# One decoder layer in float32: SBUF convolution tiles, a second product snapshot and separate PSUM banks in the ConvFFN's up projection

### What does this kernel compute?

```python
x1 = x + gt1 * _merge(conv_o, o, lp)
h2 = _rmsnorm(x1, lp['norm2']) * (1 + sc2) + sh2
u = jnp.dot(h2, lp['w_up'])                      # 2048 -> 2 * 5632
u_hist = ...                                     # two earlier rows ahead of u
y = x1 + gt2 * _ffn(u_hist, lp)

def _ffn(u_hist, lp):
    uc = _dwconv_valid(u_hist, lp['w_dw_f'], lp['b_dw_f'])   # 3 taps, a channel at a time
    gate, val = jnp.split(uc, 2, axis=-1)
    return jnp.dot(jax.nn.silu(gate) * val, lp['w_down'])
```

### Which lines change?

The convolution of both halves (`conv`) moves from PSUM banks 4 to 7 into two parts of the SBUF tile `four`, and the gated result `gout` to a third part of `four` and to `rstd`. The banks that come free take products 4, 5 and 6 (banks 6, 7, 4 instead of 0, 3, 2), and the down projection's even row tiles (banks 6 and 7 instead of 0 and 1). ScalarE copies product 1 to SBUF too (`p5`), with the same function as product 0, and the waits of `product` are fitted to that. Small transposes (`state_rows`, `y_tr`) move to other banks or columns, not shown below. Ahead of the loop the order of ScalarE's work changes (evacuation and silu ahead of the splits of units 6 and 7, T1h ahead of the first split of the loop), `operand_forms` no longer waits for unit 7's low part, and the loads of the first tile are issued in the order of slots 3, 2, 0, 1 instead of 0, 1, 2, 3.

```diff
...
         T1h = at(o_c, "T1h", [128, 8, TH], F32R)
         T4h = at(o_c + 4 * TB, "T4h", [128, 8, TH], F32R)
         p1 = at(o_c + 8 * TB, "p1", [128, TH])
+        p5 = at(o_c + 8 * TB + TB // 2, "p5", [128, TH])
         u2 = at(o_c + 9 * TB, "u2", [128, TH])
         g32 = [at(o_c, "g32a", [128, GT, T]), at(4 * TB, "g32b", [128, GT, T])]
         gH = [at(o_c + 4 * TB, "gHa", [128, GT, T], F32R), at(XB, "gHb", [128, GT, T], F32R)]
         gL = [at(0, "gLa", [128, GT, T], F32R), at(XB + 4 * TB, "gLb", [128, GT, T], F32R)]
-        gout = [four[:, CV:CV + T], four[:, CV + T:CV + 2 * T]]
+        gout = [four[:, 2 * CV:2 * CV + T], rstd[:, :]]
         x1_far = nc.dram_tensor("x1_far", [KT, 128, T], F32, kind="Internal").ap()
         g_far = nc.dram_tensor("g_far", [FT, 128, T], F32, kind="Internal").ap()
         o_f = o_x + KT * TB
...
         cin = at(o_f, "cin", [128, 2, CV])
         up = cin[:, :, 0:2 + SEQ]
         us = cin[:, :, 2 + SEQ:].rearrange("p v (b t) -> p v b t", b=DB)
-        vals = four[:, 0:CV - 2]
+        conv = [four[:, v * CV:v * CV + CV - 2] for v in range(2)]
         sF = at(o_f + 4800, "sF", [128, FT * 2, 2 * DB])
         uS = at(o_f + 10432, "uS", [128, 2, 2 * GT, 2 * DB])
         uP = at(o_f + 11456, "uP", [128, 2, 2 * GT, 2])
...
                 sp.wait_ge(*free)
                 sp.dma_start(x1T[:, 4 * a:4 * a + 4, :], x1_far[4 * a:4 * a + 4].rearrange("k p t -> p k t")).then_inc(s_x1i[a].sem, 16)
-            for s in range(4):
+            for s in (3, 2, 0, 1):
                 block(0, s)
             g_out(0)
             for i in range(NU - 1):
...
             def taps(f, v):
                 ch = f + v * FT
-                if v:
-                    w(act, s_gt, f)
-                elif f:
-                    act.wait_ge(s_c3, conv_count(f - 1, 0))
+                w(act, s_gt, f)
                 bias, tap = vT[:, 2, ch:ch + 1], vT[:, 5, ch:ch + 1]
-                A.activation(conv(v), cin[:, v, 0:CV - 2], ACT.Identity, bias=bias, scale=tap).then_inc(s_t0, 1)
+                A.activation(conv[v], cin[:, v, 0:CV - 2], ACT.Identity, bias=bias, scale=tap).then_inc(s_t0, 1)
                 last_rows_of(f, v)
             def last_rows_of(f, v):
...
                     act.wait_ge(*(raw_in({0: 0, 2: 3, 5: 1}[p], i) if p in (0, 2, 5) else s_sum.at(4 * i + {1: 1, 4: 2, 3: 3, 6: 4}[p])))
                 A.activation(w_half(whi, i, p, h), form_of(p)[:, h * 512:h * 512 + 512], ACT.Copy).then_inc(s_hi, 1)
-            def snap(i):
-
-                act.wait_ge(*product_done(i, 0))
+            def snap(i, which):
+
+                act.wait_ge(*product_done(i, which))
                 if i:
-                    act.wait_ge(*s_c11.at(i))
-                A.activation(p1[:, :], bank(0, 128, 0, TH), ACT.Copy).then_inc(s_snap.sem, 1)
+                    act.wait_ge(*(s_u4 if which else s_c11).at(i))
+                    if which:
+                        act.wait_ge(*s_cv[1].at(i))
+                A.activation((p1, p5)[which][:, :], bank(which, 128, 0, TH), ACT.Copy).then_inc(s_snap.sem, 1)
             def form_rows(n, src, dst):
...
             def silu_gate(f):
                 act.wait_ge(s_c3, 2 * f + (1 if f < 2 else 2))
-                A.activation(vals, vals, ACT.Silu).then_inc(s_gl, 1)
+                A.activation(conv[0], conv[0], ACT.Silu).then_inc(s_gl, 1)
...
             act.sem_inc(s_foo[1], 16)
             u = Tally(U_FFN)
             hi(u, 4, 2)
+            up_evac(u, 2, 0, 0, 0)
+            silu_gate(0)
+            up_evac(u, 3, 0, 0, 1)
             hi(u, 6)
-            up_evac(u, 2, 0, 0, 0)
             hi(u, 7)
-            up_evac(u, 3, 0, 0, 1)
-            silu_gate(0)
             up_evac(u, 5, 0, 1, 0)
+            act.wait_ge(s_form.sem, s_form.done + 4)
+            form_rows(0, x1T[:, 0:8, 0:TH], T1h[:, :, :])
             form_hi(0, 0, 0)
-            act.wait_ge(*s_form.at(3))
-            form_rows(0, x1T[:, 0:8, 0:TH], T1h[:, :, :])
-            act.wait_ge(*s_form.at(4))
             form_rows(1, x1T[:, 8:16, 0:TH], T4h[:, :, :])
             silu_gate(1)
             form_hi(0, 0, 1)
...
                     form_hi(i, 1, 1)
                     first_tap(f - 1, 1)
                     form_hi(i, 2, 0)
-                snap(i)
+                snap(i, 0)
                 form_hi(i, 2, 1)
                 form_hi(i, 3, 0)
                 if i == 0:
                     form_rows(3, x1T[:, 0:8, TH:T], XL[:, 0:8, TH:T])
                 form_hi(i, 3, 1)
+                snap(i, 1)
                 if i % 4 == 3:
                     fo_rows(i // 4, i // 4 % 2)
                 form_hi(i, 4, 0)
...
                 for nn in range(2):
                     n = 2 * m + nn
                     pe.wait_ge(s_dy, 16 * g + n + 1)
-                    if d == 0 and nn:
-                        pe.wait_ge(*s_cv[0].at(NU))
                     for k in range(GT):
                         a = k * 256 + nn * 128
                         hp, lp = whi[:, d % 2, a:a + 128], wlo[:, d % 2, a:a + 128]
                         for wt, x in ((hp, gH), (hp, gL), (lp, gH)):
                             for t in range(2):
-                                ins = mm(pair(2 if nn else 0)[:, t, :], wt, x[g % 2][:, k, t * TH:t * TH + TH],
+                                ins = mm(pair(2 if nn else 6)[:, t, :], wt, x[g % 2][:, k, t * TH:t * TH + TH],
                                          start=k == 0 and wt is hp and x is gH, stop=k == GT - 1 and wt is lp)
                     ins.then_inc(s_used if nn else s_dq, 1)
...
             def product(i, p):
-                dst = bank((0, 1, 2, 3, 0, 3, 2)[p], 128, 0, TH)
-                if p == 0:
-                    pe.wait_ge(*(s_q.at(2 * i) if i else (s_uv, 3)))
-                elif p == 1:
-                    pe.wait_ge(*(s_u4.at(i) if i else (s_uv, 3)))
+                dst = bank((0, 1, 2, 3, 6, 7, 4)[p], 128, 0, TH)
+                if p < 2:
+                    pe.wait_ge(*(s_snap.at(2 * i - 1 + p) if i else (s_uv, 3)))
                 elif p == 2:
-                    pe.wait_ge(*(s_cv[0].at(i) if i else (s_uv, 4)))
-                elif p == 3:
+                    pe.wait_ge(*(s_cv[1].at(i) if i else (s_uv, 4)))
+                elif p == 5:
                     w(pe, *s_c11.at(i))
-                elif p == 4:
-                    pe.wait_ge(*s_snap.at(i + 1))
-                elif p == 5:
-                    pe.wait_ge(*s_q.at(2 * i + 1))
-                else:
-                    pe.wait_ge(*s_cv[1].at(i + 1))
+                elif p == 6:
+                    w(pe, *s_cv[0].at(i))
                 if i == 0 and 1 <= p <= 4:
                     pe.wait_ge(s_g, p)
                 xh, xl = operands[p]
...
-            pe.wait_ge(*s_u4.at(NU))
+            pe.wait_ge(*s_c11.at(NU))
             for g in range(NG):
                 pe.wait_ge(s_g, 4 + g + 1)
                 for m in range(8):
...
             def operand_forms():
-                dve.wait_ge(s_lo, Tally(U_FFN).index(7) + 1)
                 TT(b11, b12, b11, ALU.subtract).then_inc(s_form.sem, 1)
                 dve.wait_ge(*s_form.at(1))
                 TT(b12, b22, b12, ALU.subtract).then_inc(s_form.sem, 1)
...
                 ch = f + v * FT
                 tap = lambda k: vT[:, 5 + k, ch:ch + 1]
                 dve.wait_ge(s_t0, conv_count(f, v))
-                link(STT(conv(v), cin[:, v, 1:CV - 1], tap(1), conv(v), ALU.mult, ALU.add))
-                if v == 0:
-                    w(dve, s_gt, f)
-                STT(conv(1) if v else vals, cin[:, v, 2:CV], tap(2), conv(v), ALU.mult, ALU.add).then_inc(s_c3, 1)
+                link(STT(conv[v], cin[:, v, 1:CV - 1], tap(1), conv[v], ALU.mult, ALU.add))
+                STT(conv[v], cin[:, v, 2:CV], tap(2), conv[v], ALU.mult, ALU.add).then_inc(s_c3, 1)
             def gate(f):
...
                 dve.wait_ge(s_gl, f + 1)
                 if f >= 2:
                     dve.wait_ge(*s_go[f % 2].at(16 * (f // 2)))
-                sample = [ap.rearrange("p (b t) -> p b t", b=DB)[:, :, 0:DS]
-                          for ap in (four[:, 2 + SEQ:CV], bank(7, 128, 2, 2 + DB * (2 + DS)))]
-                TT(gout[f % 2][:, 0:SEQ], vals[:, 0:SEQ], bank(6), ALU.mult)
+                sample = [four[:, v * CV + 2 + SEQ:v * CV + CV].rearrange("p (b t) -> p b t", b=DB)[:, :, 0:DS] for v in range(2)]
+                TT(gout[f % 2][:, 0:SEQ], conv[0][:, 0:SEQ], conv[1][:, 0:SEQ], ALU.mult)
                 TT(by8(gout[f % 2][:, SEQ:T]), sample[0], sample[1], ALU.mult).then_inc(s_gt, 1)
             def add_forms(i, which):
...
             def late_sum(i):
                 dve.wait_ge(*product_done(i, 3))
-                dve.wait_ge(*s_snap.at(i + 1))
-                TT(u2[:, :], p1[:, :], bank(3, 128, 0, TH), ALU.add).then_inc(s_q.sem, 1)
-                dve.wait_ge(*s_q.at(2 * i + 1))
+                dve.wait_ge(*s_snap.at(2 * i + 1))
```

(36 more changed lines are left out.)

### Where does the old version spend its time?

One profiled execution on the slowest core, in us unless ns is written; L12 is line 12 of the kernel. 1 busy time (PEld: TensorE's weight loads), 2 busy tenths in 40 slices (PEclk: granted clock), 3 DMA queues, 4 the chain that ended last, 5 costly groups with the idle time before them and its releaser, 6 DMA issues.

```text
span 2956.5 us, 52668 instructions
## 1 busy us (share of the span) xinstructions
PE 2778.2 (94%) x20368; PEld 2531.7 (86%) x20368; DVE 1739.9 (59%) x3011; ACT 1067.3 (36%) x1970; POOL 1489.3 (50%) x1894
## 2 busy tenths in 40 slices
PE   5798899999989888998999999999999999999999
PEld 2287488889974558997999999999999989999998
DVE  2224469999877643225767776777776744444342
ACT  2212423332114433215555555555555522121212
POOL 0044344443340054446677777777777744445453
PEclk8899999999999999998999999999999999999999
DMA  8832255562248783343234333333433452332323
GB/s 274 273 108 59 64 177 176 176 180 60 73 142 304 223 255 117 120 136 87 66 106 118 106 104 115 110 100 110 121 99 106 137 188 99 102 118 95 118 80 100
DMA packets 473921, 391.94 MB, mean 133 GB/s; under 512 B 29416, under 2 KB 402820, under 8 KB 473092
## 3 DMA queue, kind: packets, MB, share of 16 engines
q1 hardware_dynamic: 462914, 363.24, 40.1%
q0 software_dynamic: 8704, 19.27, 2.1%
q10 hardware_dynamic: 2075, 6.34, 0.7%
HBM read 363.85 MB, written 25.66 MB: 132 GB/s over the span
## 4 chain that ended last, share of the span: by engine, by line
PE 76%; DVE 12%; DMA 3%; POOL 3%; issue 3%; ACT 2%; ACTq 0%; SPq 0%; DVEq 0%; POOLq 0%
PE ps L2020 30%; PE ps L1432 17%; PE ps L1982 17%; PE ps L1466 3%; DMA raw<-in_w_ada 3%; DVE ye L2289 2%; DVE yb L2286 2%; POOL wlo L934 2%; DVE prod L2270 1%; DVE scP L2197 1%; PE ps L1844 1%; POOL wlo L929 1%; PE ps L1598 1%; POOL wlo L880 1%; PE ps L1891 1%
## 5 line engine op out<-in xcount | busy, mean ns | idle before, releaser
L929 POOL TENSOR_TENSOR wlo<-raw,whi 128x256 fp32r<-128x256 f32 x672 | 579.9, 894 | 250.7 <-ACT whi L1300 250.7
L880 POOL TENSOR_TENSOR wlo<-raw,whi 128x256 fp32r<-128x256 f32 (+1 forms) x424 | 358.7, 876 | 474.3 <-ACT whi L979 474.3
L934 POOL TENSOR_TENSOR wlo<-raw,whi 128x256 fp32r<-128x256 f32 x352 | 273.1, 807 | 297.1 <-ACT whi L1322 297.1
L2020 PE MATMUL ps<-XH,whi 128*128 128x288 f32 x1344 | 397.9, 296 | 7.2 <-POOL wlo L929 7.2
L1432 PE MATMUL ps<-XH,whi 128*128 128x288 f32 (+1 forms) x1760 | 392.0, 304 | 8.2 <-POOL wlo L880 6.7
L2020 PE MATMUL ps<-XH,wlo 128*128 128x288 f32 x1344 | 397.7, 296 | 0.0
L2020 PE MATMUL ps<-XL,whi 128*128 128x288 f32 x1344 | 397.7, 296 | 0.0
L2020 PE MATMUL ps<-x1R,whi 128*128 128x288 f32 x1344 | 396.4, 295 | 0.0
L1432 PE MATMUL ps<-XL,whi 128*128 128x288 f32 (+1 forms) x1760 | 379.6, 297 | 0.0
L1432 PE MATMUL ps<-XH,wlo 128*128 128x288 f32 (+1 forms) x1760 | 378.3, 296 | 0.0
L1300 ACT ACTIVATE whi<-raw 128x512 fp32r<-128x512 f32 x420 | 263.7, 629 | 272.1 <-PE ps L2020 237.7
(11 more groups left out here) (378 smaller groups left out, 5993.8 us busy)
## 6 DMA issues: line engine op xcount, KB each, us to landing
raw<-in_w_ada SPq DMA_DIRECT2D x192, 512.0 KB, 4.8
raw<-in_w_up SPq DMA_DIRECT2D x176, 512.0 KB, 4.3
raw<-in_w_down SPq DMA_DIRECT2D x88, 512.0 KB, 3.4
raw<-in_w_in SPq DMA_DIRECT2D x68, 512.0 KB, 5.2
Vp<-in_cache_v POOLq DMA_DIRECT2D x128, 128.0 KB, 4.3
raw<-in_w_out SPq DMA_DIRECT2D x32, 512.0 KB, 3.9
g_far<-four SPq DMA_DIRECT2D x44, 288.0 KB, 2.4
raw<-in_cache_k SPq DMA_DIRECT2D x64, 128.0 KB, 2.3
```

Source lines behind the costliest of these rows:

```text
L880: last = G.tensor_tensor(l[:, a:a + width // 4], raw_of(u, m)[:, a:a + width // 4], h[:, a:a + width // 4].bitcast(F32), ALU.subtract)
L929: last = G.tensor_tensor(lp[:, a:a + 256], src[:, a:a + 256], hp[:, a:a + 256].bitcast(F32), ALU.subtract)
L934: last = G.tensor_tensor(wlo[:, d % 2, a:a + 256], raw[:, d % 4, a:a + 256], whi[:, d % 2, a:a + 256].bitcast(F32), ALU.subtract)
L2020: ins = mm(dst, wt, x(4 * h + k), start=h + k == 0 and wt is a and x is xh, stop=h == 1 and k == 3 and wt is b)
```

### How fast was the old version?

| | |
|---|---|
| time, median of 3 executions | 2965.11 us (2958.14 to 2966.8) |
| profiled execution: its time, its span | 2958.14 us, 2956.5 us |
| TensorE (PE) busy | 2778.2 us, 94% |
| VectorE (DVE) busy | 1739.9 us, 59% |
| GpSimd (POOL) busy | 1489.3 us, 50% |
| ScalarE (ACT) busy | 1067.3 us, 36% |
| granted TensorE clock, mean | 0.971 |
| L2020, the 42 tiles' matmuls | first 1419.5 us, last 2368.8 us |
| ScalarE's copy of product 0 (`snap`, L1307) | 41 in the loop, 412 ns mean |
| VectorE's convolution passes (L2568, L2571) | 830 to 840 ns mean |

### Did it help?

Run time went up by 1.3%.

The changed kernel takes 2999.7 us (median of 6; 2997.28 to 3006.42) against 2959.95 us before (median of 6), a ratio of 1.0134 with a 95% interval of 1.0116 to 1.0151: slower by some 40 us. The profiled execution took 3009.53 us with a span of 3007.6 us; about 10 us of that lie ahead of everything that the change touches, so the two traces are compared from the end of the second norm (the memset of `up`, at 1387.5 us before and 1397.5 us after).

What follows compares the result with a forecast made beforehand. The prediction took TensorE to bound the loop over the 42 tiles, so only the entry could pay: 2965.1 us less 2 us gives 2963 us, range 2954 to 2978 us.

Steps and rivals of the forecast that it cites:

- TensorE sets the pace in the loop, so looser PSUM waits pay nothing: Loop over the 42 up-projection tiles: TensorE busy 259.64 of 260 us, so removing PSUM waits that end early gains nothing.
- The 42 snapshots of 0.41 us fall on an engine with room: Loop: the extra ScalarE copies of product 1, about 0.41 us each, fall on an engine busy just over half the time.
- rival at 2984 us: Loop: convolution passes in SBUF halve GpSimd's speed, 1.7 us a tile lost, 0.5 surfacing, 21 us in all; slower, chance 0.22.
- the sum of the forecast: Whole kernel: 2965.1 us before, less 2 us at the entry to the loop, gives 2963 us.
- a lead of 1.5 us: Middle of a loop tile: GpSimd's results are ready about 1.5 us ahead of need, hiding part of any slowdown.
- The entry gains 2 us: Entry to the loop: earlier evacuation saves about 1.2 us, silu and second split come about 1.5 us earlier, 1 us taken back.
- this collision: Entry: GpSimd's subtractions for units 6 and 7 run beside VectorE's operand forms; with later splits and loads, 1 us taken back.
- The exit keeps its 4.2 us wait for the first residual: Exit of the loop: the 4.2 us wait stays, its cause being silu behind the third split; no gain.

### Why was the prediction wrong?

The main cause of the 40 us is contention between VectorE and GpSimd once the convolution lies in SBUF. With only the convolution, the silu and the gate's inputs moved to SBUF, the kernel took 2983.86 us against 2958.6 us, 25 us more, and its loop over the 42 tiles lost 24.1 us, where the changed kernel's lost 28.5. The path is this. VectorE's passes now read both large inputs from SBUF; they go from 0.84 to 1.31 and 1.19 us, and the subtractions by which GpSimd makes the low parts of the weights (`wlo`) from 884 to 1168 ns. GpSimd is then busy for 241.86 of 260 us, and TensorE's weight loads wait 24.9 us for low parts in the loop, where they waited 1.2 us. The chain of work in the middle of the loop, which was TensorE for 96.5% before, is now 53.2% GpSimd's subtractions, 43.3% TensorE and nothing of VectorE.

With half of GpSimd's subtractions left out of the changed kernel, and the convolution passes as long as ever, the loop fell to 944.1 us and the kernel to 2966.14 us. The contention was shown by itself too: four added passes of 512 columns a tile took 749 ns each and left GpSimd at 883 ns while their second input came from PSUM; with that input in SBUF they took 1085 ns, GpSimd 1039 ns, and the kernel 38 us more (there by VectorE's own late sums, on which TensorE waited). The Trainium skill has the rule in "SBUF — State Buffer", section "Who interferes with whom": a VectorE instruction with two SBUF inputs contends with a GpSimd instruction that reads SBUF, one with at most one SBUF input, outside the 2-port modes, does not. By that pair of runs, this chip agrees.

Point by point:

- *TensorE sets the pace in the loop, so looser PSUM waits pay nothing.* Right of the kernel before: no wait for a bank shows in its trace or in that of the changed kernel, and the second snapshot alone gave 0.9994 of the time (0.9977 to 1.0011). The new banks of products 4, 5 and 6 were not run by themselves. That TensorE would go on setting the pace behind the change was wrong.
- *The 42 snapshots of 0.41 us fall on an engine with room.* Right, by the same run: its loop was 1.2 us longer, and not the 17 us of all snapshots together.
- *The convolution in SBUF is not in the sum, only a rival at 2984 us with a chance of 0.22 for slower.* This is the step that failed: the sum of the forecast had no term for the contention, and it cost 25 us. The slowdown of GpSimd beside VectorE had been read at the entry of the kernel before (eight subtractions in 12.00 us against two in 1.44), and was then priced only in the rival, as passes of 0.84 us that cost GpSimd 1.7 us a tile, with a lead of 1.5 us in front of it. But the passes grew too, and with them other instructions of VectorE whose inputs had been in SBUF all along (the sum of two weight blocks from 1.23 to 1.64 us). GpSimd's work a tile went from 16.7 to 20.6 us with the convolution alone in SBUF, 3.9 more and not 1.7, and to 21.5 of 23.3 us in the changed kernel. The lead itself was about right. In the kernel before, the twelve subtractions that now stand in the chain took 9.80 us. They now take 12.46 us, 2.7 more, and a turn of the loop is 0.8 us longer, so some 1.9 us were hidden (an estimate from one turn of each trace). With the convolution alone 24.1 / 42 = 0.57 us a tile surfaced, where the rival had 0.5. That the rival's 2984 us is the 2983.86 us of that run is luck: its loss for GpSimd was less than half of the measured one, it let nearly a third of it surface where a seventh did, and its 21 us stood on a time of 2963 us, where the run's 25 us stand on 2958.6. The mechanism and its sign were in the text, as the less likely case.
- *The entry gains 2 us.* Wrong in sign: the loop began 39.6 us behind the norm instead of 32.0. The first evacuation did come earlier (TensorE's wait for it fell from 1.2 to 0.2 us), but the eight subtractions for units 6 and 7, the last weight blocks ahead of the loop, ran beside VectorE's operand forms, whose wait had kept them apart, and took 15.67 us instead of 5.64. TensorE waited 3.0 us for one of them. The first weight loads of the loop now wait for the last of them, and land 5.5 us later still, ahead of the first sum and split. The prediction named this collision and took 1 us for it; the series grew by 10 us, and the loop began 7.6 us later. With the old entry in the changed kernel the time was 2991.72 us, 8 us less. In the kernel before, the new entry alone moved the start by 5.7 us but the time by only 1.0003 (0.9988 to 1.0018), so how much of it lasts there is open.
- *The exit keeps its 4.2 us wait for the first residual.* Near enough: that wait is 4.7 us, and 4.2 us behind a GpSimd low part replace 2.7. 1.4 us more lie between the loop and the down projection.

By the runs, 25 us belong to the convolution's place, about 8 us to the entry, nothing that can be measured to the snapshot. Of the remaining 6 or 7 us, 3 are in the loop, which loses 28.5 us where the convolution and the snapshot alone lose 24.1 and 1.2; whether the new banks and the new order of the sums have a part in that is open. The down projection's 3.6 us are unexplained: in kernels where it is unchanged it varied from 584.7 to 588.2 us.

### What carries over to other kernels?

Before a tile moves from PSUM to SBUF, count the large SBUF inputs of every VectorE instruction that touches it: the second one is paid by VectorE and by GpSimd, if GpSimd reads SBUF at that time. Price it over the whole turn: the passes at the longer time that they then take, and the other instructions of both engines that they push onto each other; here GpSimd had 27% idle and lost 20 points of it. Then ask whether the circle of GpSimd's series, the multiplication behind it and the split that waits for its slot is still shorter than TensorE's turn. And a wait that seems idle, as the one of the operand forms for the last low part, may be what keeps two engines off SBUF at the same time: look at what will run beside what before it is taken out.

### What did the runs show of the hardware?

The cost of a meeting isn't bounded by the other's one instruction. In the changed kernel with the old entry, a convolution pass of 592 columns, 0.83 us when GpSimd is idle, took 6.07 us. First VectorE's timeline, then GpSimd's:

```profile
1392.50 6.07 DVE L2557 SCALAR_TENSOR_TENSOR four<-cin,vT,four 128x592 f32<-128x592 f32 x1 [7.22 <-ACT four L1269]
1398.61 0.83 DVE L2558 SCALAR_TENSOR_TENSOR four<-cin,vT,four 128x592 f32<-128x592 f32 x1
```

```profile
1386.76 5.61 POOL L877 TENSOR_TENSOR wlB<-raw,whB 128x256 fp32r<-128x256 f32 x8 [3.18 <-ACT whB L976]
1392.32 5.63 POOL L877 TENSOR_TENSOR wlo<-raw,whi 128x256 fp32r<-128x256 f32 x8
```

The pass begins 0.18 us behind the first of eight subtractions that follow one another without a gap, and ends 0.62 us behind the last; GpSimd keeps its 0.70 us each. In the kernel with the convolution alone in SBUF the same pass took 6.03 us. In the changed kernel the first pass fell at the end of such a series (GpSimd until 1404.67 us) and took 1.52 us, again ending some 0.6 us behind it. It can also go the other way: at the changed entry GpSimd's series for units 6 and 7 was under way when VectorE's forms of 2304 columns began, and yet they took 2.97 to 3.11 us each against 2.56 us alone, while the eight subtractions took 15.67 us against 5.64. The Trainium skill says in "SBUF — State Buffer", section "SBUF: two separate sides", that the one that starts first gets the shared ports for the whole instruction and the other fully blocks. These rows agree that one of the two stops; in the first case the stop lasted over a series of instructions, and what decides which engine gets the next turn is not shown by any run here.

Two smaller things. A sum of 64 columns went from 0.21 to 0.75 us when its second input moved to SBUF; in proportion it lost the most here. And with half of GpSimd's subtractions left out the passes stayed at 1.30 and 1.28 us. In the one tile looked at, each of the four still met a subtraction (about 0.46 us above the 0.83 us alone), so it seems to be the meetings that count, and not GpSimd's busy share.
